# A decoder trunk on eight cores: attention probabilities transposed by DMA, attention and the beginning of the kernel reordered

## What was changed

- The eight TensorE transposes and ScalarE's copy of each tile become one DMA with transposition from PTOK to the tile's columns of H, issued by ScalarE after the normalisation. A second PTOK buffer lies in KV and is used by every other tile from tile 5 on; before that there is one. All that waited for the transposes waits for the landing instead.
- In attention no cache unit is read in tiles 0 and 1, two in each of tiles 2 to 5; one norm scale and the last two blocks' normalised chunks are made later, and the second output projection of a tile takes PSUM bank 4 or 5 in turn. The last blocks' projections take fixed banks.
- The sums of squares follow their projection by 8000 streamed columns instead of by a number of steps.
- At the beginning the input is loaded by GpSimd's queue, interleaved with the first weights; the third input piece is normalised up front, and the first two tiles of the gating projection take each weight quarter in turn.

```diff
...
 HALO = 16
+BEHIND = 8000
...
         VWO = YAf[:, 8192:16384].rearrange("p (k c) -> p k c", k=8)
-        PTOK = EOb[:, 0:1024]
+        PTOK = (EOb[:, 0:1024], KV[:, 2048:3072])
         PT2 = YAf[:, 0:2112].bitcast(F32).rearrange("p (j c) -> p j c", j=2)
...
-            if t < 4:
-                return (8 + t,)
-            if t < 6:
-                return (12 + 2 * (t - 4), 13 + 2 * (t - 4))
-            if t < 8:
+            if t < 2 or t in (6, 7):
                 return ()
-            return (16 + 2 * (t - 8), 17 + 2 * (t - 8))
+            return (2 * t + 4, 2 * t + 5) if t < 6 else (2 * t, 2 * t + 1)
+
+        def p_buffer(ti):
+            return ti % 2 if ti > 4 else 0
...
-        SUMS = {0: [(2, (0, 1, 2, 3))], 2: [(3, (0, 1, 2, 3))], 3: [(4, (0, 1, 2, 3))], 5: [(5, (0, 1))], 6: [(5, (2, 3))],
+        SUMS = {2: [(3, (0, 1, 2, 3))], 3: [(4, (0, 1, 2, 3))], 5: [(5, (0, 1))], 6: [(5, (2, 3))],
                 8: [(6, (0, 1, 2, 3))], 10: [(7, (0, 1, 2, 3))], 12: [("mem", (0, 1, 2, 3))]}
...
                    9: (7, (0, 1, 2, 3)), 11: ("mem", (0, 1, 2, 3))}
-        SCALES = {0: 2, 2: 3, 3: 4, 6: 5, 8: 6, 10: 7, 12: "mem"}
-        CHUNKS = {0: (2, 0, 8), 2: (3, 0, 8), 3: (4, 0, 4), 4: (4, 4, 8), 6: (5, 0, 4), 7: (5, 4, 8), 8: (6, 0, 4), 9: (6, 4, 8),
+        SCALES = {2: 3, 3: 4, 6: 5, 8: 6, 10: 7, 12: "mem"}
+        CHUNKS = {2: (3, 0, 8), 3: (4, 0, 4), 4: (4, 4, 8), 6: (5, 0, 4), 7: (5, 4, 8), 8: (6, 0, 4), 9: (6, 4, 8),
                   10: (7, 0, 4), 11: (7, 4, 8)}
...
-            def step(behind=None):
-
-                count[0] += 1
-                while pend and pend[0][0] + (behind or (3 if BLK[pend[0][1][1]][1] == 512 else 4)) <= count[0]:
+            def step(columns):
+
+                count[0] += columns
+                while pend and pend[0][0] + BEHIND <= count[0]:
                     norm_pair(*pend.pop(0)[1])
...
                 free[k] = by
-                step()
+                step(nk * n)
...
+            def v_first(w):
+                q.wait_ge(*T.at("h", 0, piece(0, 1)))
+                ks = [next_pair("v", 0, ti) for ti in (0, 1)]
+                for qd in range(4):
+                    wv = loaded(w[qd])
+                    for ti in (0, 1):
+                        for kc in range(8):
+                            mm = pe.matmul(PSA[:, ks[ti] + qd // 2, (qd % 2) * 256:(qd % 2) * 256 + 256],
+                                           lhsT=H[:, kc, ti * 128:(ti + 1) * 128], rhs=wv[:, kc, :], start=(kc == 0), stop=(kc == 7))
+                        if qd == 3:
+                            mm.then_inc(*T.sig("pe_done", "v", 0, ti))
+                            free[ks[ti]] = free[ks[ti] + 1] = ("v normed", 0, ti)
+                    if qd == 2:
+                        for p in range(4):
+                            norm_pair(0, 2, p)
+
             def v_proj(i, ti, w):
...
                 for o, ti in enumerate(VORDER):
-                    v_proj(i, ti, w)
+                    if i == 0 and ti == 0:
+                        v_first(w)
+                    elif i or ti > 1:
+                        v_proj(i, ti, w)
                     for what, pairs in SUMS.get(o, []) if i == 0 else []:
...
                     free[k] = ("wqk copy", i, h, jp)
-                    step()
+                    step(1024)
...
                     free[k] = ("vwo copy", i, h, u)
+                    step(1024)
...
                 mm.then_inc(*T.sig("pe_done", "scores", i, ti))
-
-            def p_transpose(i, ti, bank):
-                q.wait_ge(*T.at("p dve", i, ti))
-                k = next_bank("p transpose", i, ti, bank=bank)
-                for j in range(8):
-                    mm = pe.transpose(out=bankb(k)[:, j * 128:(j + 1) * 128], in_=PTOK[:, j * 128:(j + 1) * 128], identity=ident[:])
-                mm.then_inc(*T.sig("pe_done", "p transpose", i, ti))
-                free[k] = ("pt", i, ti)
-
-            def o_proj(i, b, fc, bank=None, behind=None):
+                count[0] += 8192
+
+            def o_proj(i, b, fc, bank=None):
                 n = 2 * i + 2
                 if fc == 0:
+                    q.wait_ge(*T.at("pt", i, tiles(b)[-2]))
                     q.wait_ge(*T.at("pt", i, tiles(b)[-1]))
...
                 free[k] = ("res", "o out", i, fc, b)
-                step(behind)
+                step(8 * width)
                 if fc % 2:
...
                     if t < 4:
-                        absorb_o(i, t, wo[t], (other, other + 1, 4, 5))
+                        absorb_o(i, t, wo[t], (other, other + 1, 5, 4))
                     if outs:
-                        o_proj(i, *outs[0], bank=other, behind=1)
-                    if t:
-                        p_transpose(i, t - 1, 4)
+                        o_proj(i, *outs[0], bank=other)
                     if t == 7:
...
                     if outs:
-                        o_proj(i, *outs[1], bank=5, behind=1)
-                o_proj(i, 2, 6, bank=0, behind=1)
-                o_proj(i, 2, 7, bank=5, behind=1)
-                p_transpose(i, 15, 4)
+                        o_proj(i, *outs[1], bank=4 + t % 2)
+                o_proj(i, 2, 6, bank=0)
+                o_proj(i, 2, 7, bank=5)
                 sample_transpose(i, "so", bank=1)
+                for fc, k in enumerate((2, 3, 0, 5, 2, 3, 4, 1)):
+                    o_proj(i, 3, fc, bank=k)
                 ring[0] = 2
-                for fc in range(8):
-                    o_proj(i, 3, fc, behind=3)
                 sample_out(i, wo)
...
                             square(0, b, p)
-                        if b < 2:
-                            norm_rs(0, b)
+                        norm_rs(0, b)
                 for o, ti in enumerate(VORDER):
...
-            def pt_copy(i, ti):
-                k = T.bank.get(("p transpose", i, ti), 0)
-                evict(H[:, :, ti * 128:(ti + 1) * 128], ("p transpose", i, ti), bankb(k).rearrange("p (d t) -> p d t", d=8), AF.Copy,
-                      ("pt", i, ti))
+            def transpose_p(i, ti):
+                q.wait_ge(*T.at("p dve", i, ti))
+                act.dma_start(out=H[:, :, ti * 128:(ti + 1) * 128], in_=PTOK[p_buffer(ti)], transpose=True).then_inc(
+                    *T.dma("pt%d" % p_buffer(ti), "pt", i, ti))
...
                     wqk_copy(i, h, 2)
-                    if h == 1:
-                        norm_rs(2 * i + 1, 3)
                 for t in range(16):
...
                             *T.sig("act_done", "s exp", i))
-                    if t:
-                        pt_copy(i, t - 1)
+                    if t == 1:
+                        norm_rs(2 * i + 1, 3)
                     if t in (9, 13):
                         norm_rs(n, (t - 9) // 4)
+                    transpose_p(i, t)
                     if t >= 5:
...
                 square(n, 2, 3)
-                pt_copy(i, 15)
                 square(n, 3, 0)
...
                             q_pad(i)
-                        if j and 3 <= fc < 7:
+                        if j in (1, 2, 3) and 3 <= fc < 7:
                             h_chunk(n, MIX[j - 1], 2 * (fc - 3))
...
                     q.wait_ge(*T.at("p dve", i - 1, 15))
+                if which and pr == 0 and i:
+                    q.wait_ge(*T.at("pt", i - 1, 15))
                 out = VT[:, 2 * pr:2 * pr + 2, :] if which else KT[:, 2 * pr:2 * pr + 2, :]
...
                     h_all(0, 1)
+                    h_all(0, 2)
                 for o, ti in enumerate(VORDER):
...
                 if ti:
-                    q.wait_ge(*T.at("p transpose", i, ti - 1))
+                    q.wait_ge(*T.at("pt", i, ti - 1 if ti < 5 else (4 if ti == 5 else ti - 2)))
                 elif i % 2 == 0:
...
                 for h in range(4):
-                    dve.tensor_scalar(out=PTOK[:, h * 256:(h + 1) * 256], in0=E32[:, h * 256:(h + 1) * 256],
+                    dve.tensor_scalar(out=PTOK[p_buffer(ti)][:, h * 256:(h + 1) * 256], in0=E32[:, h * 256:(h + 1) * 256],
                                       scalar1=RC[:, ti % 2, h:h + 1], scalar2=None, op0=ALU.mult).then_inc(
...
                         residual("o out", i, outs[1][1], outs[1][0])
-                    if 2 <= t < 6:
-                        h_chunk(2 * i + 1, 3, 2 * (t - 2))
-                        h_chunk(2 * i + 1, 3, 2 * (t - 2) + 1)
+                    if t < 6:
+                        for kc in ((t,) if t < 4 else (2 * t - 4, 2 * t - 3)):
+                            h_chunk(2 * i + 1, 2, kc)
+                    elif t < 10:
+                        h_chunk(2 * i + 1, 3, 2 * (t - 6))
+                        h_chunk(2 * i + 1, 3, 2 * (t - 6) + 1)
                     if t == 7:
...
+            def x_load(b):
+                t0, width = FIRST[b]
+                pool.dma_start(out=XP[:, :, t0:t0 + width], in_=x_d[:, :, t0:t0 + width]).then_inc(*T.dma("x_in%d" % b, "x loaded", b))
+
+            x_load(0)
+            x_load(1)
```

(28 more changed lines are left out.)

## The computation

```python
def cross_attend(h, k, v, w_q, w_o):
    b, L, _ = h.shape
    q = (h @ w_q).reshape(b, L, XA_HEADS, XA_HD)
    s = jnp.einsum('blhd,bmhd->bhlm', q, k).astype(jnp.float32) * (XA_HD ** -0.5)
    p = jax.nn.softmax(s, axis=-1).astype(v.dtype)
    o = jnp.einsum('bhlm,bmhd->blhd', p, v).reshape(b, L, D_MODEL)
    return o @ w_o
...
    for i in range(DEPTH):
        j = i // 2
        hp = rms_norm(xp, norm_mix_g[i])
        hs = rms_norm(xs, norm_mix_g[i])
        if i % 2 == 0:
            ...
            op, buf_p, _ = pool_sgu_mixer(hp, zero_buf, 0, *prm)
        else:
            ...
            op, buf_p = short_conv_mixer(hp, zero_buf, w_in_c[j], conv_w[j], w_out_c[j])
        xp = xp + op
        kp, vp = memory_kv(mem_prompt, norm_mem_g[i], w_k[i], w_v[i])
        xp = xp + cross_attend(rms_norm(xp, norm_xattn_g[i]), kp, vp, w_q[i], w_o[i])
        xs = xs + cross_attend(rms_norm(xs, norm_xattn_g[i]), cache_mem_k[i], cache_mem_v[i], w_q[i], w_o[i])
```

## The kernel as it stood

| | |
|---|---|
| profiled execution | 2811.45 us; span of its slowest core 2809.9 us |
| busy, share of the span | TensorE 2689.4 us (96%), VectorE 1622.3 (58%), ScalarE 907.8 (32%) |
| chain that ended last, by engine | TensorE 87%, DMA 5%, VectorE 4%, ScalarE 2% |
| DMA | 222.49 MB, 79 GB/s on average; software queue 40.8% of 16 engines, hardware queue 5.3% |
| 0 to 50 us (start) | TensorE busy 20.47 us, DMA share 0.80, granted clock 1.00 |
| 510 to 560 us (attention of the first layer, its beginning) | TensorE 42.14 us, ScalarE 21.46, DMA share 0.82, clock 0.91 |
| 560 to 650 us (its steady tiles) | TensorE 89.30 us, VectorE 53.81, ScalarE 45.77, DMA share 0.70, clock 1.00 |
| first scores, first output projection of the first layer | 517.27 and 559.19 us |
| starts of the scores of two steady tiles | 563.73 and 571.52 us |

### Its profile

One profiled execution on the slowest core, in us unless ns is written; L12 is line 12 of the kernel. 1 busy time (PEld: TensorE's weight loads), 2 busy tenths in 40 slices (PEclk: granted clock), 3 DMA queues, 4 the chain that ended last, 5 costly groups with the idle time before them and its releaser, 6 DMA issues.

```text
span 2809.9 us, 47582 instructions; the slowest of 8 cores (2795.2 to 2809.9 us)
## 1 busy us (share of the span) xinstructions
PE 2689.4 (96%) x17296; PEld 1544.6 (55%) x17296; DVE 1622.3 (58%) x3067; ACT 907.8 (32%) x1852; POOL 198.4 (7%) x367
## 2 busy tenths in 40 slices
PE   5899999899999999998999999989999999999898
PEld 4655555446555555554486555644555555555444
DVE  4644765556555455665564357565665655556556
ACT  3410233454232122334442113334433212233353
POOL 0000001110000000110100000110100000000110
PEclk9999999999999999999999999999999999999999
DMA  8422356873224222397722214575623231326956
GB/s 205 66 53 55 49 85 98 137 125 62 42 43 69 45 42 42 56 118 122 132 62 54 40 25 79 93 127 103 114 53 61 42 57 22 77 42 67 142 91 166
DMA packets 84643, 222.49 MB, mean 79 GB/s; under 512 B 19296, under 2 KB 29664, under 8 KB 84224
## 3 DMA queue, kind: packets, MB, share of 16 engines
q0 software_dynamic: 50688, 181.43, 40.8%
q1 hardware_dynamic: 33728, 38.03, 5.3%
HBM read 381.20 MB, written 21.73 MB: 143 GB/s over the span
## 4 chain that ended last, share of the span: by engine, by line
PE 87%; DMA 5%; DVE 4%; ACT 2%; issue 1%; POOL 0%; SPq 0%; DVEq 0%; ACTq 0%; POOLq 0%
PE PSA L349 63%; PE PSA L566 7%; PE PSA L589 7%; PE PSA L414 4%; DMA SCR<-ck 3%; PE PSA L329 2%; PE PSA L401 2%; DMA SCR<-cv 1%; DVE H L918 1%; PE PSA L575 1%; DMA XP<-x 1%; ACT SQF L712 1%; DVE NM L1209 1%; PE PSA L608 1%; PE PSA L612 1%
## 5 line engine op out<-in xcount | busy, mean ns | idle before, releaser
L349 PE MATMUL PSA<-H,WB 128*128 128x512 bf16 (+2 forms) x7680 | 1349.3, 338 | 1.9 <-DVE YA L1007 1.9
L349 PEld LDWEIGHTS PSA<-H,WB 128*128 128x128 bf16 x7680 | 751.2, 98 | 591.1 <-issue 2.1
L349 PE MATMUL PSA<-YA,WB 128*128 128x512 bf16 (+2 forms) x2560 | 461.9, 338 | 0.0
L931 DVE TENSOR_TENSOR XP<-PSA,XP 128x512 f32<-128x512 f32 (+2 forms) x480 | 280.0, 585 | 263.5 <-PE PSA L349 219.6
L690 ACT ACTIVATE SCR<-PSA 128x512 f32<-128x512 f32 (+5 forms) x320 | 164.6, 514 | 629.7 <-PE PSA L349 614.1
L349 PEld LDWEIGHTS PSA<-YA,WB 128*128 128x128 bf16 x2560 | 248.9, 98 | 196.7 <-issue 3.5
L690 ACT ACTIVATE YA<-PSA 128x512 bf16<-128x512 f32 (+1 forms) x304 | 159.4, 531 | 393.9 <-PE PSA L349 288.2
L1166 DVE SCALAR_TENSOR_TENSOR SCR<-SCR,GV 128x512 f32<-128x512 f32 (+1 forms) x320 | 206.2, 644 | 92.8 <-ACT SCR L690 75.9
L712 ACT ACTIVATE SQF<-XP 128x1024 bf16<-128x1024 f32 (+3 forms) x192 | 158.6, 843 | 286.5 <-DVE XP L931 218.1
L589 PE MATMUL PSA<-H,YA 128*128 128x512 bf16 (+1 forms) x1280 | 242.9, 337 | 2.8 <-ACT H L690 2.8
L566 PE MATMUL PSA<-YA,H 128*128 128x512 bf16 x1024 | 240.0, 388 | 0.6
(11 more groups left out here) (110 smaller groups left out, 1691.5 us busy)
## 6 DMA issues: line engine op xcount, KB each, us to landing
SCR<-ck POOLq DMA_DIRECT2D x64, 512.0 KB, 18.3
SCR<-cv POOLq DMA_DIRECT2D x64, 512.0 KB, 9.6
WB<-w_in_c POOLq DMA_DIRECT2D x64, 512.0 KB, 11.8
WB<-w_in_ab POOLq DMA_DIRECT2D x40, 512.0 KB, 11.6
WB<-w_out_ab POOLq DMA_DIRECT2D x16, 512.0 KB, 9.5
WB<-w_k POOLq DMA_DIRECT2D x16, 512.0 KB, 8.0
WB<-w_v POOLq DMA_DIRECT2D x16, 512.0 KB, 9.9
WB<-w_q POOLq DMA_DIRECT2D x16, 512.0 KB, 16.4
```

The lines of the kernel that those rows point to most:

```text
L349: mm = pe.matmul(PSA[:, k, 0:n], lhsT=wv[:, kc, c0:c0 + 128], rhs=src[:, kc], start=(kc == 0), stop=(kc == nk - 1))
L931: dve.tensor_tensor(out=XP[:, fc, t0:t0 + width], in0=PSA[:, k, 0:width], in1=XP[:, fc, t0:t0 + width], op=ALU.add).then_inc(*T.sig("dve_d ...
```

## On the chip

New time over old: 1.0511, so slower.

The changed kernel takes 2958.26 us (median of 4 runs, 2939.85 to 3285.74), the kernel before 2837.15 us beside it (median of 4). The ratio is 1.0511, 95% interval 1.041 to 1.0612; ratios leave out the runs in which one half of the chip was disturbed (3285.74 us is one), and where such a run was profiled, the cores of its other half are read. The profiled execution took 2939.85 us.

What follows compares the result with a forecast made beforehand. TensorE was taken as the bound, busy 96% of the span. Gains 33 + 6 + 28 + 6 + 10 = 83 us, less 34 us latency, net about 50 us (1.8%): 2761 from the profile, 2812 from the median, forecast 2785 us, range 2710 to 2875.

Steps and rivals of the forecast that it cites:

- the landing time: Attention's new transposing transfers, before output projections: 6.5 us estimated per landing, 2.1 us more than the 4.4 us available each.
- what leaves TensorE: TensorE's stream in attention: 512 transposes leave, gaining 33 us for them and 6 us for the waits ahead of them.
- the first projection 31 us after the first scores: Start of a layer's attention: four transfers must land within some 31 us, leaving about 4.4 us each.
- the reordering: Moved cache reads gain 28 us, later sums of squares 6, and an earlier start of TensorE's steady work some 10.
- The cache term: Cache reads moved from attention's first two tiles to later ones: 28 of 33.5 us of cache-transfer waits should go.
- where it hurts: Single-buffered tiles through tile 4: 2.1 us too many, times 4 tiles, times 4 layers, 34 us lost.
- The strongest other way that I named: Cache and weight transfers late every tile: 2.5 us over 64 tiles, 160 us lost, about 2900; slower by over 2%: 0.24.

## Afterwards

### Why the prediction was wrong

I forecast a gain of 1.8% (2785 us) and gave a slowdown by over 2% a chance of 0.24. The kernel became 5.1% slower. The step that failed is the landing time of the new transfers: I took 6.5 us for each, and only for the first tiles of a layer.

**The main cause.** The transposing transfer of 256 KB goes out as 1056 packets, 66 on each DMA engine, and during attention these take turns with the long packets of the sample caches and weights. Quiet, it lands in 3.1 us; beside them in up to 35 us. TensorE's order has no work for that long: it stopped 85.2 us for output projections, 67.5 us for scores and 64.3 us for squares. With the cache transfers cut to an eighth and the instructions unchanged, all landings were within 6.7 us and the kernel took 2730.23 us, 0.966 of the kernel before. The two profiles, 2938.3 and 2728.7 us long, have the same number of instructions, so the 209.6 us between them can be split: TensorE is idle 276.4 us in one and 96.6 us in the other, 179.8 us more, and busy 2661.9 against 2632.1 us, 29.8 us more for the same work, which is the clock (0.964 against 0.993 on average).

What each part of the transfer costs can be read from attention's tiles alone (four layers together, mean of a profile's cores, us; new order: with the reordering of the change):

| kernel | first scores to first projection | first to last projection |
|---|---|---|
| before | 172.6 | 444.4 |
| new order, transposes on TensorE | 141.4 | 444.6 |
| new order, transposing transfer, cache transfers cut to an eighth | 126.5 | 423.3 |
| new order, plain store in 2 KB rows instead | 186.7 | 457.2 |
| new order, plain copy in 256-byte pieces instead | 232.3 | 476.2 |
| new order, transposing transfer (the change) | 236.6 | 503.9 |
| old order, transposing transfer (cores 4 to 7) | 192.0 | 527.1 |

From the third row to the sixth the two columns grow by 190.7 us together. The plain copy in small pieces, which transposes nothing, already costs 158.7 of them, the store in 2 KB rows 94.1; the last 32.0 us belong to the transposing transfer itself.

**Right: what leaves TensorE.** I counted 33 us for the transposes and 6 for their waits. With the cache transfers short, attention's tiles took 550.9 us against 588.9 us with the transposes on TensorE and full cache transfers: 38 us, of which 5.0 are cache waits in these tiles, which the cut removed too. No run parts the rest further. I had put the first projection 31 us after the first scores; with the cache transfers short it came after 30.7 to 34.3 us.

**Right in direction, too large: the reordering.** I gave it 28 us from cache waits, 6 from squares and 10 from the beginning, 44 in all. Alone, with the transposes left on TensorE, it made the kernel 1.6% faster (ratio 0.984, interval 0.977 to 0.992), 31.5 us between the profiles: cache waits (keys and values) fell from 34.8 to 17.3 us, those for squares from 35.9 to 30.2, and the first scores came 9.3 us earlier. The cache term was the one mis-sized, and for a reason that I had not looked for. In attention's tiles the waits did fall by about what I had priced, from 34.8 us to 5.0. But 12.3 us came up ahead of the first scores of the second and fourth layers, where the cores of the kernel before had waited at most 2.9 us. Why the loads come late there, no run tells.

**Wrong: the landing time.** This is the step that failed. I took one landing of 6.5 us for every tile, between 2.6 and 3.9 us of large transfers on a quiet queue and 11.0 us of stores on a busy one. Landings were about 3 us for 26 of 64, 6 to 10 us for 14 and over 10 us for 24 (counted from issue to last packet). I had priced the transfer by its bytes. The number of packets decides most of it, and the 256-byte transposed rows give 1056 of them. A plain copy of the same bytes in 256-byte pieces landed in up to 30.1 us; a plain store in 2 KB rows, from the same place in the order, in 11.1 us at most on the slowest core and 14.8 us on any. (The store goes to HBM, the copy stays in SBUF; no run separates that from the size of the pieces.) A mean of the right size would still have misled, because a stop of 20 us isn't made good by four landings of 3 us.

The Trainium skill, page "DMA: Bandwidth & Descriptors", section "Queues, rings and completion order", says that each DMA engine goes round between its queues packet by packet. The trace agrees for plain transfers: the store in 2 KB rows had 9 packets on each engine and let 10 or 11 of the cache and weight queue through meanwhile, and the first copy in 256-byte pieces started 708 packets in its first 16 us while that queue started 739. The first transposing transfer kept that pace only in its first 6 us (265 against 280). Later single packets of it took up to 7.5 us, where no packet of a plain copy took over 0.12 us. So the turns explain most of its landing, but not all.

**Wrong: where it hurts.** I let only tiles 0 to 4 lose, where the buffer is single, 34 us in all. They lost 70.8 us against the kernel before, and the tiles behind them 76.6 us; against the new order with the transposes on TensorE, which is what the landings must be set against, 107.1 and 74.5 us. Two buffers from the first tile gained nothing that can be measured (ratio 1.042, interval 1.033 to 1.051, to the kernel before, against 1.0511, interval 1.041 to 1.061), and the profile shows what stands in the way. Transposing transfers follow one another in the queue, and an issue while the one before is unfinished can hold ScalarE's instruction stream: in the changed kernel 10 were issued more than 2 us before the one ahead was through, and 7 of them held it for 4.5 to 10.0 us. The timeline of the changed kernel, tile 9 of the first layer:

```profile
612.83 10.02 ACTq L868 DMA_TRANSPOSE H<-KV  x1
...
622.95 1.06 ACT L723 ACTIVATE SQF<-XP 128x1024 bf16<-128x1024 f32 x1 [10.54 <-issue]
...
624.15 1.01 PE L329 MATMUL PSA<-SQF,onesb 128*128 128x512 bf16 x2 [6.68 <-ACT SQF L723]
```

The issue takes 10.02 us, the squares behind it on ScalarE come 10 us late, and TensorE waits 6.68 us for them. The 64 issues add up to 128.5 us on ScalarE, against 82.7 us with short cache transfers. ScalarE is the engine that also empties score and projection banks, so a copy taken off its busy time (66.3 us) came back as time in which it may do nothing.

**The strongest other way that I named** was that the transfer takes engine time from cache and weight transfers, so that these come late: 2900 us. The time came near that figure by another road. The waits on cached keys fell to 1.2 us, the cache and weight queue's median packet stayed at 324 ns, and its packets took 1116 us per engine in all, against 1146 before; the others hardly suffered from the transfer, it suffered from them.

**Left out: the clock.** I priced waits as idle time alone. After the first long stop 12 score matmuls took 5.28 us, at a granted clock of 0.50, where 15 had taken 3.61. In the first layer's stretch from first scores to first projection the mean granted clock was 0.75, against 0.92 before:

```profile
505.24:573.85 68.61, 32.05 (x173) 13.64 (x175) 19.57 (x40) 14.35 (x50) 3.70 (x7) 0.75 0.86 109
573.85:698.00 124.15, 104.63 (x675) 51.27 (x687) 70.24 (x145) 40.71 (x113) 11.74 (x22) 0.92 0.68 111
```

and in the kernel before:

```profile
517.27:559.19 41.92, 34.06 (x213) 15.13 (x210) 19.46 (x42) 17.21 (x52) 4.01 (x7) 0.92 0.79 131
```

(Window, length, busy us of TensorE, its weight loads, VectorE, ScalarE and GpSimd, clock, DMA share, GB/s.)

**What stays open.** The transfer alone in the old order cost 4.4% (1.0403 to 1.0471), mostly in the later tiles; together with the reordering it cost 5.1%, though the reordering alone gains 1.6%. By the means of the table, the transfer costs the first tiles 95 us in the new order (236.6 against 141.4) and 19 in the old (192.0 against 172.6), and the tiles behind 59 and 83 us. Why the two orders differ so much in the first tiles, by when the cache loads run or by what TensorE has left to do meanwhile, no run tells apart. Nor does one tell whether the 32 us of the transposing transfer itself are its held issues or its long packets.

### What to carry to other kernels

Before a transfer replaces a product on the critical path, ask what else is on the DMA engines in that stretch, into how many packets the transfer is cut, and how long the order of the other engines can do without it in the worst case: 256 KB in 66 packets per engine took 1.4 us quiet and 20 us beside 512 KB transfers. Its issue is better put on an engine whose order holds nothing urgent, since both the wait for its source and the issue itself stop that engine; no run here tried that. Taking work off a fully busy TensorE pays only while it stays fully busy; a stop also costs clock, here 29.8 us besides 179.8 us of idle time.

### What was not expected of the hardware

- A transposing transfer issued while another is in flight can hold the issuing engine, up to 10.0 us on the slowest core and 15.8 us on any; plain transfers in its place took 0.33 us (2 KB rows) and 0.60 us (256-byte pieces) to issue, even beside cache transfers. Alone, the transposing issue takes 1.25 us.
- Transfers of ScalarE's queue that met cache traffic, in large rows or small pieces, transposing or not, waited about 4 us for their first packet (3.8 to 4.7 us in the first tile of every layer), against 0.8 to 1.3 us on a quiet queue.
- Beside cache traffic single packets of 256 bytes took up to 9.2 us in transposing transfers, 227 of 67584 over 1 us; in plain copies of the same pieces none took over 0.12 us.
